# First weights in four parts, later gating of transfers, and a new order of head 0's preparation in an eight-core encoder

### What does this kernel compute?

```python
def short_conv_mixer(h, w_in, conv_w, w_out):
    b_gate, c_gate, u = jnp.split(h @ w_in, 3, axis=-1)
    return (b_gate * causal_dwconv(c_gate * u, conv_w)) @ w_out

def shared_kv(h, ...):
    hn = rms_norm(h, kv_in_norm)
    c_kv = rms_norm(hn @ w_dkv, kv_latent_norm)            # (B,S,256)
    k_rope = rope(hn @ w_kr, positions)                    # (B,S,64), shared over heads
    k_nope = (c_kv @ w_uk).reshape(b, s, 8, 128)
    v = (c_kv @ w_uv).reshape(b, s, 8, 128)

def mla_attention(h, ...):
    c_q = rms_norm(h @ w_dq, q_latent_norm)                # (B,S,384)
    q = (c_q @ w_uq).reshape(b, s, 8, 192)
    q_nope, q_rope = q[..., :128], rope(q[..., 128:], positions)
    # scores of both parts, block-causal mask in chunks of 64, softmax, times v
    return o @ w_o

for layer in range(2):
    hn = rms_norm(h, attn_norm[layer])
    h = h + (short_conv_mixer(hn, ...) if layer == 0 else mla_attention(hn, ...))
    h = h + conv_ffn(rms_norm(h, ffn_norm[layer]), ...)
    if layer == 0:
        kv = shared_kv(h, ...)
return rms_norm(h, final_norm)
```

### What does the change do?

The first weights come in four transfers, each for two chunks of features, and each pair of chunks of the paced units waits for its own blocks of the weights alone. The second weights come in two halves, behind x's third and fourth pieces; tile 1's x waits for the first half, the third weights for tile 1's third piece, and the fourth for the third weights. The convolution of the first block is finished ahead of the second block, and tile 1's first scalings are recorded after the second block's first group of products. The first copies of the rotary tables cover two tiles instead of one. Head 0's preparation has another order; the scalings of tile 3's latents and the copy of the rotary keys go from the head to the steps; early pieces of head 0 go over 20 steps instead of 8, and the next head's pieces start after 22 steps there. The value copies of even tiles of head 0 that were on VectorE go to ScalarE where the pieces name it.

```diff
@@ -428,12 +428,21 @@
 
             def xin(tt, after):
                 sdma(H(0, tt, 8), xT_d[tt], "x%d" % tt, r=after)
-            win(0)
-            win(1, [H(4, 0, 2)])
+            def win_part(j, i, n, after=()):
+                sz = 3072 // n
+                off = (0, 6 * K)[slot_of[j]] + i * sz * 2
+                part_ = W2.at(off, sz)
+                add("pool", lambda e: e.dma_start(out=part_.ap, in_=win_d[j, :, i * sz:(i + 1) * sz],
+                                                  max_dma_last_dim=4096), r=after, w=[part_], dma="wp%d%d" % (j, i))
+                return part_
             for q4 in range(4):
-                sdma(H(2 * q4, 1, 2), xT_d[1, :, q4 * 1024:(q4 + 1) * 1024], "x1_%d" % q4, r=[H(6, 0, 2)])
-            win(2, [H(2, 1, 2)])
-            win(3, [H(6, 1, 2)])
+                win_part(0, q4, 4)
+            w1a = win_part(1, 0, 2, [H(4, 0, 2)])
+            win_part(1, 1, 2, [H(6, 0, 2)])
+            for q4 in range(4):
+                sdma(H(2 * q4, 1, 2), xT_d[1, :, q4 * 1024:(q4 + 1) * 1024], "x1_%d" % q4, r=[w1a])
+            win(2, [H(4, 1, 2)])
+            win(3, [slots[2]])
             xin(2, [slots[2]])
             xin(3, [slots[3]])
             add("pool", lambda e: e.dma_start(out=cbb.b16[:, 128:384], in_=cb_d[:, 128:384], max_dma_last_dim=4096),
@@ -477,12 +486,15 @@
                 arr = [As(k, tt) for k in range(8)]
                 if paced:
                     for k in range(8):
+                        for f in fill.get(k, ()):
+                            f()
+                        wk = View(slot.ap, slot.res[k * 768 // 512:((k + 1) * 768 + 511) // 512])
                         for which, bank in ((1, bc), (2, bu), (0, bb)):
                             add("pe", lambda e, k=k, which=which, bank=bank: e.matmul(
                                 banks[bank][:, :], wv[:, k, which, :], arr[k].ap, start=(k == 0), stop=(k == 7)),
-                                r=[slot, arr[k]], w=[PS[bank]])
-                        for f in fill.get(k, ()):
-                            f()
+                                r=[wk, arr[k]], w=[PS[bank]])
+                    for f in fill.get(8, ()):
+                        f()
                 for gi, (which, bank) in enumerate(() if paced else ((1, bc), (2, bu), (0, bb))):
                     mm_group(bank, [(wv[:, k, which, :], arr[k].ap) for k in range(8)], [slot] + arr)
                     for f in fill[gi:gi + 1]:
@@ -543,13 +555,12 @@
             def rawfill(tt, eng):
                 mm = norms[tt].mm
                 return {2: [mm, lambda: feed(tt, 2, eng)], 4: [mm, lambda: feed(tt, 3, eng)], 6: [mm],
-                        7: [mm, lambda: fin2(norms[tt], tt)]}
+                        8: [mm, lambda: fin2(norms[tt], tt)]}
             feed(0, 0, "dve")
             feed(0, 1, "dve")
             unit(0, 0, rawfill(0, "dve"), paced=True)
-            unit(1, 0)
-            feed(1, 0, "act")
-            feed(1, 1, "act")
+            drain_tail()
+            unit(1, 0, [lambda: (feed(1, 0, "act"), feed(1, 1, "act"))])
             drain_tail()
             unit(0, 1, rawfill(1, "act"), paced=True)
             unit(1, 1)
@@ -890,7 +901,7 @@
             lat = kvq(2, lat)
             lat = kvq(3, lat)
             lo, hi = slice(0, 64), slice(64, 128)
-            for j, (b0, n) in enumerate(((0, TT), (TT, 3 * TT))):
+            for j, (b0, n) in enumerate(((0, 2 * TT), (2 * TT, 2 * TT))):
                 cj, tj = E.at(10 * K + 4 * b0, n, F32), W2.at(4 * b0, n, F32)
                 for i, half_ in enumerate((lo, hi)):
                     add("sp", lambda e, half_=half_, cj=cj, tj=tj: e.dma_start(out=cj.ap[half_, :], in_=tj.ap[lo, :]),
@@ -989,7 +1000,7 @@
                 out = []
                 for tt in tts:
                     for f in (p_k, p_qn, p_v):
-                        out.append(lambda f=f, tt=tt: f(hd, tt, pool, eng if f is not p_v else "dve"))
+                        out.append(lambda f=f, tt=tt: f(hd, tt, pool, eng if f is not p_v or tt % 2 == 0 else "dve"))
                 return out
 
             def rope_pieces(pr, tts, pool):
@@ -1066,13 +1077,14 @@
             t01 = head_pieces(0, (0, 1), mb, "act")
             r01 = rope_pieces(0, (0, 1), mb)
             t2_ = head_pieces(0, (2,), mb, "act")
-            head = t01[:5] + r01[:1] + t01[5:] + r01[1:3] + t2_[:2] + r01[3:] + t2_[2:]
+            head = t01[:2] + r01[:2] + t01[2:] + t2_[:1] + r01[2:3] + t2_[1:2] + r01[3:] + t2_[2:]
+            later, lat = [f for x in lat[2:3] + lat[4:] for f in x], lat[:2] + lat[3:4]
             for i, p in enumerate(head):
                 p()
                 play(lat, i)
             steps = [(hd, qt, kb) for hd in range(NHEAD) for qt in range(NTT) for kb in range(4 * qt + 4)]
             LOOK = 2
-            early, late = head_pieces(0, (3,), mb_) + rope_pieces(0, (2, 3), mb_), []
+            early, late = rope_pieces(0, (2,), mb_) + later + rope_pieces(0, (3,), mb_) + head_pieces(0, (3,), mb_), []
             sq_ = []
             for j in range(LOOK):
                 sq_.append(emit_S(*steps[j]))
@@ -1093,13 +1105,14 @@
                 sbk = sq_.pop(0)
                 if i + LOOK < len(steps):
                     sq_.append(emit_S(*steps[i + LOOK]))
-                if k < 10:
-                    while n_early and n_early - len(early) < (k + 1) * n_early / 9 and early:
+                ew = 22 if hd == 0 else 10
+                if k < ew:
+                    while n_early and n_early - len(early) < (k + 1) * n_early / (ew - 1) and early:
                         early.pop(0)()
                     if not n_early and n_late - len(late) < (k + 1) * n_late / 37 and late:
                         late.pop(0)()
                 else:
-                    lim = (k + 1) * n_late / 37 if not n_early else (k - 9) * n_late / 28
+                    lim = (k + 1) * n_late / 37 if not n_early else (k + 1 - ew) * n_late / (38 - ew)
                     while n_late - len(late) < lim and late:
                         late.pop(0)()
                 if k == 39:
```

### Where does the old version spend its time?

How to read it: one execution, slowest core, us unless ns; L and a number is a source line. 1 busy time by engine, 2 the same in 40 slices (tenths; PEclk the granted TensorE clock), 3 DMA queues, 4 the chain that set the end, 5 groups by cost and what they waited for, 6 DMA issues and landing times.

```text
span 1629.2 us, 22883 instructions; the slowest of 8 cores (1626.6 to 1629.2 us)
## 1 busy us (share of the span) xinstructions
PE 1579.5 (97%) x7640; PEld 728.6 (45%) x7640; DVE 1073.2 (66%) x1714; ACT 626.9 (38%) x1107; POOL 84.6 (5%) x110
## 2 busy tenths in 40 slices
PE   4999999999999999999899999999999999999996
PEld 1444444444444444444454545444444444444442
DVE  3678867777779977674533333316877777777777
ACT  3621134322222222456566666663432222222243
POOL 0000000212100000000000000000000000000000
PEclk9999999999999999999999999999999999999998
DMA  8721404232223231103100000050421313131105
GB/s 172 169 40 30 72 16 65 40 72 40 39 34 58 35 50 17 23 1 47 27 9 1 8 1 1 5 88 1 65 40 27 52 27 52 27 51 28 27 1 207
DMA packets 29234, 71.79 MB, mean 44 GB/s; under 512 B 1792, under 2 KB 3072, under 8 KB 28224
## 3 DMA queue, kind: packets, MB, share of 16 engines
q0 software_dynamic: 24960, 47.39, 18.7%
q1 hardware_dynamic: 4160, 22.94, 4.3%
HBM read 107.48 MB, written 8.39 MB: 71 GB/s over the span
## 4 chain that ended last, share of the span: by engine, by line
PE 94%; DVE 2%; DMA 2%; ACT 1%; issue 1%; DVEq 0%; ACTq 0%; SPq 0%; POOLq 0%
PE ps L303 76%; PE ps L1048 4%; PE ps L1050 3%; PE ps L1021 3%; PE ps L1020 3%; PE ps L330 2%; DMA sb_W<-w_in 1%; PE ps L964 1%; PE ps L481 1%; DVE sb_h L350 1%; DMA sb_E<-sb_W 0%; DVE sb_sq L977 0%; ACT sb_sq L321 0%; ACT sb_E L1042 0%; ACT sb_sq L1056 0%
## 5 line engine op out<-in xcount | busy, mean ns | idle before, releaser
L303 PE MATMUL ps<-sb_A,sb_W 128*128 128x512 bf16 x3856 | 858.4, 379 | 0.0
L303 PEld LDWEIGHTS ps<-sb_A,sb_W 128*128 128x128 bf16 x3856 | 377.2, 98 | 454.8 <-issue 0.3
L303 PE MATMUL ps<-sb_B,sb_W 128*128 128x512 bf16 x1664 | 387.5, 379 | 0.0
L367 DVE TENSOR_TENSOR sb_h<-ps,sb_h 128x512 f32<-128x512 f32 x384 | 259.9, 688 | 64.2 <-PE ps L303 61.5
L644 DVE SCALAR_TENSOR_TENSOR sb_E<-sb_Dg,sb_cst,sb_E 128x512 f32<-128x512 f32 x352 | 264.8, 752 | 37.2 <-DVE sb_E L640 0.5
L649 ACT ACTIVATE sb_E<-sb_E,sb_cst 128x512 f32<-128x512 f32 x176 | 127.2, 723 | 330.6 <-DVE sb_E L644 330.4
L303 PEld LDWEIGHTS ps<-sb_B,sb_W 128*128 128x128 bf16 x1664 | 162.8, 98 | 196.3
L634 ACT COPY sb_Dg<-ps 128x512 f32<-128x512 f32 x176 | 103.0, 585 | 257.2 <-PE ps L303 257.2
L640 DVE TENSOR_SCALAR sb_E<-sb_Dg,sb_cst 128x512 f32<-128x512 f32 x176 | 86.9, 494 | 141.1 <-ACT sb_Dg L634 140.4
L936 DVE CAST sb_B<-ps 128x512 bf16<-128x512 f32 x90 | 62.2, 691 | 122.3 <-PE ps L303 61.5
L321 ACT ACTIVATE sb_sq<-sb_h 128x1024 bf16<-128x1024 f32 x80 | 84.1, 1052 | 119.9 <-DVE sb_h L367 97.1
(11 more groups left out here) (97 smaller groups left out, 823.9 us busy)
## 6 DMA issues: line engine op xcount, KB each, us to landing
sb_W<-w_up POOLq DMA_DIRECT2D x44, 512.0 KB, 6.4
sb_W<-w_down POOLq DMA_DIRECT2D x10, 1024.0 KB, 11.3
sb_W<-w_in POOLq DMA_DIRECT2D x8, 768.0 KB, 9.7
outT<-sb_h SPq DMA_DIRECT2D x3, 2048.0 KB, 7.2
sb_h<-xT SPq DMA_DIRECT2D x8, 512.0 KB, 11.5
sb_h<-xT SPq DMA_DIRECT2D x2, 2048.0 KB, 12.2
sb_W<-w_out POOLq DMA_DIRECT2D x1, 2048.0 KB, 16.2
sb_W<-w_o POOLq DMA_DIRECT2D x8, 256.0 KB, 10.1
```

What stands on the lines that cost most here:

```text
L303: ins = e.matmul(banks[bank][:, :], l, r, start=(i == 0), stop=(i == n - 1))
L367: add("dve", lambda e: e.tensor_tensor(out=hv.ap, in0=banks[bank][:, :], in1=hv.ap, op=ALU.add), r=[PS[bank], hv], w=[hv])
```

### How fast was the old version?

| | before |
|---|---|
| time, median of 3 runs | 1630.59 us (1630.1 to 1631.33) |
| the profiled execution's own time | 1631.05 us |
| its span, slowest core | 1629.2 us (cores 1626.6 to 1629.2) |
| granted clock of the cores | 0.995 to 0.997 |
| PE busy | 1579.5 us, 97% |
| DVE, ACT, POOL busy | 1073.2, 626.9, 84.6 us (66%, 38%, 5%) |
| chain of waits, by engine | PE 94%, DVE 2%, DMA 2%, ACT 1%, issue 1% |
| `w_in` transfers | 8 of 768 KB, median 9.7 us from issue to landing |

### What was expected?

The prediction took the whole span as bounded by TensorE, busy 97%. From 1630.6 us it took 5 at the start and 5 in attention, giving 1620.6; it predicted 1620.5 us, range 1615 to 1627.

### Did it help?

About level: a run takes 0.42% less time than it did.

The changed kernel takes 1623.91 us (median of 6 runs) against 1630.83 us for the kernel before beside it: ratio 0.9958, 95% interval 0.9944 to 0.9972, so 6.9 us faster. In some executions one die ran at a lower clock throughout; ratios and means over executions leave these out, while medians are over all executions, which puts them at most 0.4 us higher. The profiled execution's span is 1622.2 us (slowest of cores at 1619.8 to 1622.2), its own time 1623.82 us.

A forecast was written before the change was run, and what follows sets the result against it.

The forecast's parts named there:

- The start: At the kernel's start: second block begins at 25.5 us, not 28.48; tile 1's block ends near 39, not 44.37; 5 us saved.
- the start's gain would reach the end whole: Whole span: TensorE bounds it, so time saved where TensorE waits at the two changed places should reach the end.
- The waits for rotary products: Attention's opening: TensorE lost 5.8 us in six waits for VectorE's rotary products; 4.5 us of it would come back.
- Head 1's pieces are squeezed into 16 steps, which costs little: Steps of head 0 in attention: head 1's pieces fall into 16 steps, at little cost; no figure given.
- the spread tile 3: Attention: spreading tile 3 would save about 0.5 us more, on top of the 4.5 us from rotary waits.
- its second term: Attention's opening: 5 us saved, from 4.5 us of rotary waits and about 0.5 us from the spread tile 3.

### Why was the prediction right in direction, with a gain half as large again as the measured one?

The forecast was 1620.5 us in a range of 1615 to 1627, about 10 us saved in two equal terms: 5 at the start, 5 in attention's opening. Measured: 1623.91 us, about 6.9 saved. It was right that the chip's time follows TensorE at these two places, and the main cause of the outcome is the start: with the start's two edits alone (the transfers and the recorded order) the kernel took 1627.21 us, 3.7 less than before, and the attention edits on top bring 3.3 more.

- **The start, forecast 5 us: right.** The step said that the second block of products would begin at 25.5 us and that the first block of the next 512 positions (tile 1) would be left near 39 instead of 44.4; they came at 24.98 and 38.76 on the profile's core, and in the mean of the eight cores tile 1's block was left 5.3 us earlier. The cause is a chain of two links. With the first weights in parts, products run as pieces land and the second block starts 3.5 us earlier; with tile 1's scalings recorded ahead of the second block's convolution, ScalarE begins them at 28.75 us, when x lands, and not at 34.85. Either link alone leaves the other in the way: the transfers alone brought the block forward by 2.5 us, the order alone by 1.5, and both by 5.1.
- **That the start's gain would reach the end whole: not without the edits of attention.** Neither half of the start alone moved the time (1630.92 and 1630.98 us), and with both the cores ended 4.8 us earlier in the mean, the slowest 3.3. The prediction had no term for this, and the runs show three parts of it. Behind waits of about 2 us of TensorE in attention's opening, its granted clock fell to the 1.2 GHz level on some cores and not on others (0.54 on one, 1.00 on another in the same 6 us). On every second core a table came 0.5 us later. And with both edits the cores lay up to 5.1 us apart when they left tile 1's block (2.9 before), while the metric is the slowest of eight. In the changed kernel the two waits of about 2 us are gone, and none of the eight profiled cores shows a lower clock there.
- **The waits for rotary products, forecast 4.5 of 5.8 us back: nearly right.** In the opening they fell from 4.3 to 0.4 us, and from the end of tile 1's block to the first product of the 40 steps of head 0 it takes 734.87 instead of 738.86 us, 4.0 less; with the turn of tile 2 inside the steps, 3.4 of the 5.8 us came back. It needs the tables of two tiles in the first copies, as said: with the copies split as before the stretch took 741.13 us and the whole 1631.57.
- **"Head 1's pieces are squeezed into 16 steps, which costs little", and 0.5 us more from the spread tile 3: wrong.** This is the term that failed. The 40 steps of head 0 went from 42.96 to 44.6 us and gave back 1.6 of the 4.0 us. All pieces of the steps go through one accumulator bank; with a piece in each step TensorE waits about 0.24 us for the copy of the piece before, and with two in one step 0.94. Started earlier over more steps, but now and then two in a step, the steps took 45.7 us; with one in every second step they took 41.1, and the kernel 1620.93 us, about the time forecast. Of the 3.5 us between 44.6 and 41.1, some 2.1 are gaps ahead of the pieces and 0.6 waits for rotary turns, which that run also moved. The Trainium skill, "Perfetto Trace Analysis", section "Matmuls", says that independent groups should rotate through different banks so that the copy out of one overlaps the next group; this kernel has one bank left there, and the traces agree: the next piece starts only when the copy of the one before has ended.

So the sum failed in its second term, which was worth 4.0 - 1.6 = 2.4 us instead of 5; with the start's 5.3 that makes 7.7 us at the end of head 0, of which 6.9 stand in the time. What stays open is what decides whether a core's clock falls behind the same waits: in the kernel before it did on two of eight profiled cores, with the start's transfers alone on five, with the order alone on six, with both on three, though attention's code is the same in all four. Open too is how the 4.0 us divide between the tables, the order of the pieces, and the scalings and copies that were moved, since only the tables were changed by themselves.

### What carries over to other kernels?

When work is moved between the steps of a loop and goes through a single accumulator bank, count the distance between two pieces, not the pieces: product, copy and next product must fit between them. A wait is cheap to remove only if the next link of its chain moves too; here weights, x and the order of the scalings had to move together, and a table had to cover both tiles before its users could come earlier. And where the metric is the slowest of several cores, read a stage on all of them before a gain is called lost or won.

### What did the hardware show that was not expected?

- The same wait of about 2.1 us was followed by full speed on some cores and by 1.2 GHz for some 6 us on others (granted clock 0.54 from 776 to 782 us on core 6 of the kernel with the start's transfers alone, 1.00 on core 7). Behind longer waits, 5.25 us in the kernel with the old table split, all eight cores showed it. At the start of the changed kernel, behind the waits of 2.3 to 4.5 us for the second block's weights, five of the eight cores showed it and three did not.
- Two edits that each gained 1.5 to 2.5 us on their stage were worth 0.0 us of time alone and 3.7 us together.
- With either edit of the start and attention as before, the second tile's rotary table made VectorE wait 1.44 to 1.56 us on cores 1, 3, 5 and 7, and 0.98 to 1.12 us on cores 0, 2, 4 and 6 and on all cores of the kernel before.
- Starting products earlier, as data lands, left TensorE idle for 3.87 us ahead of the second block, whose first ten products then took 3.81 us at a granted clock of 0.56: at 0.22 us each they would have taken 2.2, so the second block took 1.6 us longer. On this core it cost nothing further on: ScalarE worked on tile 1 without a gap from 28.75 to 38.15 us, and tile 1's block was left 10.0 us after its first scaling, as on the three cores whose clock stayed up (9.98 us on each). On the other four cores with a lower clock it was 10.4 to 11.5 us.
